# Memory attention placed between the carry products, a new order of the own block's steps, and the third expert index made early

### What does this kernel compute?

```python
z = rms_norm(h) @ w_in                   # q_r, k_r, v_r, g_r, u_s5, q_m, gates
ret = retention(rope(q_r), rope(k_r), v_r); ret = ret * rsqrt(mean(ret*ret)) * silu(g_r)
ssm = s5(u_s5, ...)                      # diagonal scan, gelu, glu
k_m, v_m = split(rms_norm(mem) @ w_mem_kv)
scores = einsum("bshd,bmhd->bhsm", q_m, k_m) * MEM_HEAD_DIM ** -0.5
mattn = einsum("bhsm,bmhd->bshd", softmax(scores), v_m)
merged = sig(gate_r)*(ret @ w_branch_ret) + sig(gate_s)*(ssm @ w_branch_s5) + sig(gate_m)*(mattn @ w_branch_mem)
h = h + merged @ w_out
# PEER, 8 heads x 16 experts of 16384
q = rms_norm(h) @ w_q; s = einsum("thcd,hcnd->thcn", q, keys)
s_top, i_top = top_k(s, 16)
cand_s = s_top[...,0,:,None] + s_top[...,1,None,:]; cand_i = i_top[...,0,:,None]*128 + i_top[...,1,None,:]
s_fin, sel = top_k(cand_s, 16); idx = take(cand_i, sel); w = softmax(s_fin)
h = h + sum_k gelu(xt . u_exp[idx]) * w * v_exp[idx]
return rms_norm(h)
```

### What does the change do?

- The four attention steps move ahead: `ascore` and `anorm` to before and after `gm` 0 and 1, `aturn` after `gm` 2, `amix` after `gm` 5. `u` 7 and `uturn` come before them.
- Their tiles (`psc`, `p_t`) leave the region `m` for a region of their own, `attention` (8 KB a partition). The room comes from the scratch that the dynamic DMAs have in SBUF, cut from 16384 to 8192 bytes a partition. `uq` and `skip` move too, so two waits on the token tiles go.
- ScalarE now writes the high parts of the turned retention output and of the attention output (`ret_hl`, `mo_hl`). VectorE only subtracts.
- The own block's steps, the `low` steps among them, have a new order.
- In `sel` the third index of each head gets a computation of its own and a semaphore count of its own. Before, it came with indices 3 to 8 after the search over 50 pairs. The second one is now computed from the integer indices.

```diff
-    ("uturn",), ("state", 6), ("k", 7), ("gm", 2), ("gm", 3), ("gm", 4), ("v", 7), ("gm", 5), ("gm", 6), ("gm", 7), ("bu", 0), ("gate", 0),
-    ("gate", 1), ("q", 7), ("bu", 1), ("gate", 2), ("gate", 3), ("qkturn", 1), ("qkturn", 0), ("ascore", 0), ("ascore", 1), ("score",), ("g", 7),
-    ("aturn", 0), ("aturn", 1), ("mix",), ("amix",), ("gate", 4), ("rturn",), ("y",), ("gate", 5), ("br", 0, 2), ("glu",), ("br", 0, 1),
+    ("lturn", 2), ("lturn", 3), ("v", 5), ("u", 5), ("v", 6), ("u", 6), ("u", 7), ("k", 5), ("uturn",), ("k", 6), ("ascore", 0), ("ascore", 1), ("state", 5), ("gm", 0), ("gm", 1),
+    ("state", 6), ("k", 7), ("gm", 2), ("aturn", 0), ("aturn", 1), ("gm", 3), ("gm", 4), ("v", 7), ("gm", 5), ("amix",), ("gm", 6), ("gm", 7), ("gate", 0), ("bu", 0),
+    ("gate", 1), ("q", 7), ("bu", 1), ("gate", 2), ("qkturn", 1), ("qkturn", 0), ("gate", 3), ("score",), ("g", 7),
+    ("mix",), ("gate", 4), ("rturn",), ("y",), ("gate", 5), ("glu",), ("br", 0, 2), ("br", 0, 1),
...
-BASE, LIMIT = 16512, 229344
+BASE, LIMIT = 8320, 229344
...
-    psc = at("m", 0, "psc", [P, MH, MEM])
-    p_t = at("m", 4096, "p_t", [P, 2 * MH, P])
+    psc = at("attention", 0, "psc", [P, MH, MEM])
+    p_t = at("attention", 4096, "p_t", [P, 2 * MH, P])
...
-                    if n % PK in (0, 1, 2, 8):
+                    if n % PK in (0, 1, 2, 3, 8):
...
+            elif k == "amix":
+                by_pe(act, s)
+                act.activation(mo_hl[:, :, 0, :], bank(s)[:, 0:SW].rearrange("p (a t) -> p a t", a=2), ACT.Copy).then_inc(mo_hi, 1)
+            elif k == "rturn":
+                by_pe(act, s)
+                act.activation(ret_hl[:, :, 0, :], bank(s).rearrange("p (h t) -> p h t", h=RH), ACT.Copy).then_inc(ret_hi, 1)
...
-                link(dve.tensor_copy(ret_hl[:, :, 0, :], src))
+                dve.wait_ge(ret_hi, 1)
                 out_done(s, tt(ret_hl[:, :, 1, :], src, ret_hl[:, :, 0, :], ALU.subtract))
...
-                out_done(s, pair_out(mo_hl[:, :, 0, :], mo_hl[:, :, 1, :], src))
+                dve.wait_ge(mo_hi, 1)
+                out_done(s, tt(mo_hl[:, :, 1, :], src, mo_hl[:, :, 0, :], ALU.subtract))
...
+                tt(first_row, by_row[:, 0:1], by_col[:, 1:2], ALU.is_ge)
+                tt(row_wins, by_row, by_col, ALU.is_ge)
+                tt(step, row_code[:, 0:1], col_code[:, 1:2], ALU.subtract)
+                link(tt(steps, row_code, col_code, ALU.subtract))
+                stt(idx[:, PK * hd + 1:PK * hd + 2], step, first_row, col_code[:, 1:2], ALU.mult, ALU.add).then_inc(idx_ready, 1)
+                link(tt(steps, steps, row_wins, ALU.mult))
+                link(tt(steps, steps, col_code, ALU.add))
+                link(tt(step, steps[:, 1:2], steps[:, 0:1], ALU.subtract))
+                stt(idx[:, PK * hd + 2:PK * hd + 3], step, first_row, steps[:, 0:1], ALU.mult, ALU.add).then_inc(idx_ready, 1)
...
-    nc = bacc.Bacc("TRN2", target_bir_lowering=False, num_devices=1)
+    nc = bacc.Bacc("TRN2", target_bir_lowering=False, num_devices=1, dynamic_dma_scratch_size=8192)
```

More of the change, by code:

```diff
@@ L145 @@
     ("v", 3), ("memrow",), ("v", 4), ("k", 4), ("mv",), ("mk",), ("state", 2), ("state", 3), ("u", 3), ("u", 4), ("lturn", 0), ("lturn", 1), ("state", 4),
[2 rows of a table removed]
-    ("gate", 1), ("q", 7), ("bu", 1), ("gate", 2), ("gate", 3), ("qkturn", 1), ("qkturn", 0), ("ascore", 0), ("ascore", 1), ("score",), ("g", 7),
-    ("aturn", 0), ("aturn", 1), ("mix",), ("amix",), ("gate", 4), ("rturn",), ("y",), ("gate", 5), ("br", 0, 2), ("glu",), ("br", 0, 1),
-    ("br", 0, 0), ("br", 1, 2), ("br", 1, 1), ("gturn", 0), ("br", 1, 0), ("out_half", 0), ("gturn", 1), ("out_half", 1), ("out", 0), ("out", 1), ("hturn", 0), ("hturn", 1), ("wq", 0), ("score2", 0), ("wq", 1), ("score2", 1), ("wq", 2),
[2 rows of a table added]
+    ("gate", 1), ("q", 7), ("bu", 1), ("gate", 2), ("qkturn", 1), ("qkturn", 0), ("gate", 3), ("score",), ("g", 7),
+    ("mix",), ("gate", 4), ("rturn",), ("y",), ("gate", 5), ("glu",), ("br", 0, 2), ("br", 0, 1),
+    ("br", 0, 0), ("br", 1, 2), ("gturn", 0), ("br", 1, 1), ("br", 1, 0), ("out_half", 0), ("gturn", 1), ("out_half", 1), ("out", 0), ("out", 1), ("hturn", 0), ("hturn", 1), ("wq", 0), ("score2", 0), ("wq", 1), ("score2", 1), ("wq", 2),
     ("score2", 2), ("wq", 3), ("score2", 3), ("sel", 0), ("xe",), ("wq", 4), ("score2", 4), ("wq", 5), ("score2", 5), ("wq", 6), ("score2", 6),
@@ L159 @@
     ("x", 5), ("own_low",), ("s5", 4), ("k", 4), ("mk",), *low(("gate", 0), 0, 4), ("mtab", 0), ("mtab", 1), ("x", 6), ("mtab", 2),
[L160 to L166, removed]
+    *low(("gate", 1), 0, 4), ("x", 7), ("cs", 7), *low(("gate", 2), 0, 4), ("k", 5), ("uturn",), *low(("gate", 3), 0, 4), ("ascore", 0), ("ascore", 1), ("k", 6),
+    ("gm", 0), ("gm", 1), ("anorm",), *low("q", 0, 2), ("k", 7), ("gm", 2), ("gm", 3), ("gm", 4), *low("q", 2, 4), ("gm", 5), ("amix",), ("gm", 6), ("gm", 7),
+    ("carry",), *low("g", 0, 3), ("scan", 0), *low("g", 3, 4), *low(("gate", 4), 0, 3), ("q", 7), ("scan", 1), ("unturn", 1),
+    ("score",), *low(("gate", 4), 3, 4), *low(("gate", 5), 0, 3), ("g", 7), *low(("gate", 5), 3, 4), *low(("br", 0), 0, 1), ("mix",), ("retained",), *low(("br", 0), 1, 3), ("rturn",), ("y",), *low(("br", 0), 3, 4), *low(("br", 1), 0, 3), ("glu",), ("br", 0, 2), *low(("br", 1), 3, 4),
+    ("br", 0, 1), *low(("out", 0), 0, 1), ("br", 0, 0), *low(("out", 0), 1, 2), ("br", 1, 2), ("gturn", 0), ("br", 1, 1), *low(("out", 1), 0, 1), ("br", 1, 0),
+    *low(("out", 1), 1, 2), ("gturn", 1), *low(("out", 0), 2, 4), *low(("out", 1), 2, 4), ("out", 0), ("out", 1), ("hturn", 0),
     ("hturn", 1), ("sel", 0), ("xe",),
@@ L174 @@
     ("v", 4), ("mv",), ("u", 3), ("u", 4), ("lturn", 0), ("lturn", 1), ("lturn", 2), ("lturn", 3), ("v", 5), ("u", 5), ("v", 6), ("u", 6),
-    ("u", 7), ("v", 7), ("gate", 0), ("state", 6), ("gate", 1), ("gate", 2), ("gate", 3), ("qkturn", 1), ("qkturn", 0), ("ascore", 0),
-    ("ascore", 1), ("anorm", 0), ("anorm", 1), ("g", 7), ("aturn", 0), ("aturn", 1), ("mix",), ("gate", 4), ("y",), ("gate", 5), ("glu",), ("gturn", 0), ("gturn", 1),
+    ("u", 7), ("ascore", 0), ("ascore", 1), ("anorm", 0), ("anorm", 1), ("aturn", 0), ("aturn", 1), ("v", 7), ("amix",), ("gate", 0), ("state", 6), ("gate", 1), ("gate", 2), ("qkturn", 1), ("qkturn", 0), ("gate", 3), ("g", 7), ("mix",), ("gate", 4), ("rturn",), ("y",), ("gate", 5), ("glu",), ("gturn", 0), ("gturn", 1),
     ("hnorm",), ("wq", 0), ("wq", 1), ("score2", 1), ("wq", 2), ("score2", 2), ("wq", 3), ("score2", 3), ("sel", 0), ("xe",),
@@ L282 @@
 LAST_IN_BANK = {MAIN.bank[s]: s for s in MAIN.no}
-BASE, LIMIT = 16512, 229344
+BASE, LIMIT = 8320, 229344
 REGIONS = (("w", NSLOT * 16384), ("stage", STAGE * 2048), ("xf", 8192), ("xn", 8192), ("nh", 12288), ("kd", 4096), ("v", 4096),
            ("u", HB * 1024), ("lam", 8192), ("m", 14336), ("e", 8192), ("con", 4 * (CON_KEPT + 1)), ("bbar", 2048),
-           ("rope", 4096), ("cs", 2048), ("t", 4096), ("km", 2048), ("vm", 2048), ("small", 2560), ("own_cs", 512))
+           ("rope", 4096), ("cs", 2048), ("t", 4096), ("km", 2048), ("vm", 2048), ("small", 2560), ("own_cs", 512), ("attention", 8192))
 AT = {}
@@ L370, in build_program @@
     gm_junk = at("bbar", 0, "gm_junk", [P, 4, CARRIED], BF16)
-    uq = at("xf", 0, "uq", [P, HALF])
+    uq = at("attention", 4096, "uq", [P, HALF])
     um = at("nh", 4096, "um", [P, 2, 2, P])
     memory_q = at("cs", 0, "memory_q", [P, 2, P])
-    skip = at("xf", 2048, "skip", [P, 2, P])
+    skip = at("bbar", 1024, "skip", [P, 2, P])
     qkr = at("nh", 0, "qkr", [P, 2, HALF])
@@ L418, in build_program @@
     rest_of = at("m", 11008, "rest_of", [P, NCAND])
-    early = at("m", 11264, "early", [P, 6])
+    early = at("m", 11264, "early", [P, 14])
+    by_row, by_col, row_code, col_code, steps, row_wins = (early[:, 2 * i:2 * i + 2] for i in range(6))
+    first_row, step = early[:, 12:13], early[:, 13:14]
     junk = at("lam", 0, "junk", [P, 2, D])
@@ L468, in build_program @@
     max_ready, pinv_ready, anorm_done, mohl_ready, merged_done = sem("max_ready"), sem("pinv_ready"), sem("anorm_done"), sem("mohl_ready"), [sem(f"merged_done{i}") for i in range(2)]
+    ret_hi, mo_hi = sem("ret_hi"), sem("mo_hi")
     q0_full, q0_out, s0_full = sem("q0_full"), sem("q0_out"), sem("s0_full")
@@ L692, in _ @@
                 for n in range(PK * s[1], PK * s[1] + PK):
-                    if n % PK in (0, 1, 2, 8):
-                        pool.wait_ge(idx_ready, 4 * s[1] + (0, 1, 2, 8).index(n % PK) + 1)
+                    if n % PK in (0, 1, 2, 3, 8):
+                        pool.wait_ge(idx_ready, 5 * s[1] + (0, 1, 2, 3, 8).index(n % PK) + 1)
                     if n >= NBUF:
@@ L790, in _ @@
                 else:
-                    for part in ("k", "v", "u"):
-                        by_pe(act, (part, OWN - 1))
                     copy_out(s, uq[:, :], rs(b))
@@ L1596, in _ @@
```

(13 more changed lines are left out.)

### What did one profiled run look like?

The page is one execution under the profiler, slowest core; times in us unless marked ns, Lnnn a source line. Parts: engine busy times, 40 slices in busy tenths (PEclk is TensorE's granted clock), DMA queues, the critical chain, the costliest instruction groups (busy, mean ns, idle before and its releaser), DMA issues.

```text
span 655.8 us, 6514 instructions; the slowest of 8 cores (647.9 to 655.8 us)
## 1 busy us (share of the span) xinstructions
PE 515.8 (79%) x2054; PEld 261.5 (40%) x2054; DVE 451.3 (69%) x1175; ACT 164.3 (25%) x379; POOL 169.6 (26%) x179
## 2 busy tenths in 40 slices
PE   3999999999999898868758757748639649659765
PEld 1464586464454378623323223223213214224222
DVE  4968989798889965296593584593594494394444
ACT  4865742001142012222121120120120121021112
POOL 0025100003300013344425225325225325224300
PEclk9999999999999999987879889879778789788898
DMA  8995378354997949999999999999999999999992
GB/s 236 321 315 192 129 254 265 105 196 147 318 337 274 268 165 323 319 339 336 346 343 333 330 341 331 343 341 332 341 340 335 342 335 341 340 331 341 345 336 98
DMA packets 34594, 191.90 MB, mean 293 GB/s; under 512 B 3968, under 2 KB 4224, under 8 KB 17280
## 3 DMA queue, kind: packets, MB, share of 16 engines
q0 software_dynamic: 18432, 134.23, 60.3%
q1 hardware_dynamic: 15696, 56.66, 26.3%
q10 hardware_dynamic: 432, 0.61, 0.3%
HBM read 190.95 MB, written 0.52 MB: 292 GB/s over the span
## 4 chain that ended last, share of the span: by engine, by line
PE 41%; DMA 24%; DVE 20%; issue 11%; ACT 3%; POOL 1%; SPq 0%; POOLq 0%; DVEq 0%; ACTq 0%
DMA rows<-in_experts,idx 22%; PE main L962 10%; PE main L919 8%; PE main L920 8%; PE main L921 8%; PE main L1163 4%; DVE junk L1650 3%; DVE wf L1283 2%; DMA x_turned<-in_x_turned 1%; DVE match L1636 1%; DVE match L1637 1%; DVE chosen L1638 1%; POOL rows L699 1%; PE misc L943 1%; PE misc L1179 1%
## 5 line engine op out<-in xcount | busy, mean ns | idle before, releaser
L962 PE MATMUL main<-rows,diag 128*128 128x512 f32 x508 | 264.6, 684 | 110.3 <-ACT diag L726 110.3
L1650 DVE CUSTOM_DVE_ANT_0 junk<-rows,x_expert 128x1024 f32<-128x1024 f32 x128 | 154.0, 1224 | 124.9 <-DMA rows<-in_experts,idx 124.6
L962 PEld LDWEIGHTS main<-rows,diag 128*128 128x128 f32 x508 | 110.0, 221 | 265.0 <-issue 134.2
L699 POOL DMA_INDIRECT rows<-in_experts,idx x128 | 139.1, 1087 | 247.9 <-PE main L962 202.3
L919 PE MATMUL main<-w,x_turned 128*128 128x512 bf16 (+1 forms) x192 | 68.3, 356 | 12.6 <-DVE w L1279 9.9
L920 PE MATMUL main<-w,x_turned 128*128 128x512 bf16 (+1 forms) x192 | 68.3, 356 | 0.0
L921 PE MATMUL main<-w,x_turned 128*128 128x512 bf16 (+1 forms) x192 | 68.1, 355 | 0.0
L893 ACT ACTIVATE gel<-hid 128x4 f32<-128x4 f32 (+2 forms) x37 | 7.6, 205 | 237.6 <-DVE hid L1650 237.6
L1283 DVE TENSOR_TENSOR wf<-wf 128x1024 bf16<-128x1024 f32 x44 | 56.7, 1370 | 0.3
L726 ACT ACTIVATE diag<-con,fac 128x128 f32<-128x128 f32 x127 | 41.1, 391 | 8.3 <-DVE fac L1237 7.8
L643 POOL TENSOR_SCALAR stat<-stat 128x1 f32<-128x1 f32 (+2 forms) x11 | 5.3, 482 | 126.8 <-ACT x_rows L745 55.6
(11 more groups left out here) (363 smaller groups left out, 594.0 us busy)
## 6 DMA issues: line engine op xcount, KB each, us to landing
wf<-in_weights SPq DMA_DIRECT2D x44, 512.0 KB, 7.7
wf<-in_weights SPq DMA_DIRECT2D x4, 2048.0 KB, 9.6
stage<-in_weights SPq DMA_DIRECT2D x20, 256.0 KB, 9.7
x_turned<-in_x_turned SPq DMA_DIRECT2D x8, 512.0 KB, 8.2
x_rows<-in_x_rows SPq DMA_DIRECT2D x8, 512.0 KB, 10.1
more_stage<-in_weights SPq DMA_DIRECT2D x12, 256.0 KB, 9.4
apart<-in_weights SPq DMA_DIRECT2D x4, 512.0 KB, 6.4
rows<-in_experts,idx POOLq DMA_INDIRECT x128, 21.2
```

The costliest lines, as they stand in the source:

```text
L699: pool.indirect_dma_start(buf[n % NBUF][:, :], None, ins["experts"], bass.IndirectOffsetOnAxis(idx[:, n:n + 1], 0)).then_inc(got[n % NBUF] ...
L962: mm = pe.matmul(sum_ps[j][:, :], diag[:, n % 8, :], buf[n % NBUF][:, D + j * HALF:D + (j + 1) * HALF], start=False, stop=n == LAST - 1)
L1650: dve.tensor_tensor_reduce(junk[:, n % 2, :], buf[n % NBUF][:, 0:D], xe[:, :], 1.0, 0.0, ALU.mult, ALU.add, hid[:, n:n + 1]).then_inc(dott ...
```

### What were the times without the change?

| what | value |
|---|---|
| median of three runs | 654.54 us |
| profiled execution, its own time | 657.89 us |
| span of its slowest core (core 1) | 655.8 us |
| spans of the eight cores | 647.9 to 655.8 us |
| PE, DVE, ACT, POOL busy over the span | 515.8, 451.3, 164.3, 169.6 us |
| low parts of weights, L1283, from 170 to 232 us | 24 of 1.38 us each |
| maxima of the attention scores, L1520 | 2 of 0.68 us each |
| gathers: queue q0 | 134.23 MB, 60.3% of 16 engines' span |
| gather, median from issue to landing (L699) | 21.2 us |
| gather, longest from issue to landing | 27.1 us |
| DMA from 230 to 242 us | share 0.35, 146 GB/s |
| DMA from 242 to 300 us | share 0.97, 320 GB/s |
| DMA from 300 to 650 us | share 0.97, 331 GB/s |
| granted TensorE clock, 0 to 290 us | 1.00 |

### What did the forecast say?

Gathers keep the DMA full from about 242 us to the end, so only their start can move, behind nearly full VectorE and TensorE. 654.5 - 2.3 (front) - 1.0 (third index) = 651.2 us, range 647.5 to 655.5 us.

### Faster or slower?

Run time went up by 0.58%.

The changed kernel is slower. Its median is 659.27 us over seven runs, against 655.10 us for the kernel before (seven runs, on the same chip); the ratio is 1.0058, with a 95% interval of 1.0033 to 1.0083. One of the seven executions of the changed kernel was in a slow state with a low clock on one die (692.55 us); the ratio leaves it out, and by the ratio the loss is 3.8 us. The profiled execution took 657.81 us, and its slowest core (core 5) has a span of 655.9 us. That is hardly longer than the 655.8 us of before, but the profiled execution of before (657.89 us) was slower than all seven of that kernel, and that of after was one of the faster ones. So the two traces are compared by stage, core by core.

A forecast was written before the change was run, and what follows sets the result against it.

The forecast's parts named there:

- Moving attention takes nothing off TensorE and can only close its gap of 3.0 us from 210 to 230 us: Front before the gathers: TensorE's work stays; VectorE only runs less late, which can close TensorE's 3.0 us of idle time.
- VectorE has 4.7 us free among the carry products, and so can take attention there: From 150 to 170 us, taken to be the carry products: VectorE has 4.7 us free, TensorE none.
- The front gets 2.3 us shorter: Before the first gathers: 2.8 us of VectorE relief against 3.4 us of idle time, counted as 2.3 us gained.
- The third index gains 1.0 us: Start of the gathers: the third issues near 242 us instead of 247.1, closing a DMA gap of about 1 us.
- The scratch may limit the gathers in flight: Gathers: half of over 8 in flight still fills DMA; opposing case: 0.04 us a gather lost, 5 us, 656.5 us total.

### Why was the prediction wrong?

The prediction was 651.2 us, a gain of 3.3 us, with 647.5 to 655.5 us as its range. Measured were 659.27 us against 655.10 us: a loss of 4.2 us.

**The main cause.** In the new order TensorE has to wait for VectorE around the first carry products. VectorE makes four low pieces of gate 3 (5.05 us) ahead of the maxima of the attention scores and ahead of the read of k 6. In the kernel before, TensorE ran `u` 7 between `k` 5 and `k` 6, VectorE made the same pieces meanwhile and was 3.3 us early. Now `u` 7 runs before `k` 5: VectorE is idle for 5.7 us ahead of k 5, and late behind it. So TensorE waits 2.0 us for a bank of the scores and 0.5 to 0.9 us for k 6's keys, two waits that the kernel before did not have. A third one of 1.4 us, at a carry product, is as long as the one that it had there at `bu`. At the first or the second of these waits the granted clock fell from 2.4 to 1.2 GHz for some microseconds on five of the eight cores, which made the stage another 1.6 to 2.7 us longer on those. Two cures show that VectorE's lateness is what TensorE waits for. With k 7 given to TensorE between two carry products and VectorE's steps put to match, the waits fell to 0.3 us, the clock stayed up on all cores, and the kernel took 652.77 us, 0.27% under the kernel before. With TensorE's order left alone and two of the four low pieces moved behind the maxima, the wait for the bank fell to 0.2 us, the clock stayed up, and the kernel took 655.37 us, level with the kernel before (655.33 us). That the new place of `u` 7 made VectorE late is read off the two timelines; no run put `u` 7 back.

The points of the prediction, one by one:

- *Moving attention takes nothing off TensorE and can only close its gap of 3.0 us from 210 to 230 us.* The first half was right: TensorE was busy for 515.5 us, with 515.8 before. The gap in that window shrank to 1.4 us, but the window holds other steps after the change. From the first gate copy to the first gather the time fell by 3.1 us and TensorE's idle time by 1.2 us (from 4.2 to 3.1 us); the rest is work, attention's own above all, that now stands in front.
- *VectorE has 4.7 us free among the carry products, and so can take attention there.* This is the step that failed. The 4.7 us were read from 150 to 170 us, and the carry products of the kernel before start from 132.3 to 147.6 us. From 130 to 150 us VectorE had 2.8 us free, and a sum over a window says nothing of when it is free. The scores came at 131 us, in the middle of 5.05 us of low pieces, in a stage whose banks form a ring of three. The prediction did not look at 120 to 150 us, where all the steps in question stand, nor at the loss of `u` 7 as cover. It put new waits there at nothing; the change made TensorE's waits in this stage 3.9 to 4.3 us, where there had been 1.4 us.
- *The front gets 2.3 us shorter.* From the last `u_all` copy to the first gather it got 2.2 us longer on the cores whose clock stayed up and 3.8 to 4.8 us on the others. Without the waits, in the kernel with k 7 moved, it is 1.7 us shorter. So the size was not far off, but only for an order of steps that the change did not have, and half of the idle time saved there (1.2 of 2.4 us) lies among the carry products, where the prediction expected nothing.
- *The clock.* The prediction had no term for it. In the kernel before it was 1.00 up to 290 us, and new waits were not thought of. With them it was 0.50 from 135 to 140 us on core 5, whose clock fell at the end of 2.0 us of idle time; core 1, after 2.0 and 0.9 us, kept it at 1.00. The Trainium skill, TensorE: Matmul & The Clock Gate, section "A second HAM failure mode: psum-queue depth-cycling", says that frequent short idle times of TensorE between groups of products, as it goes through its PSUM banks, make the clock swing between its two levels. The trace agrees in part: on five cores the clock fell once at such idle time and came back, on three it did not fall.
- *The third index gains 1.0 us.* It gained nothing that shows. With the selection and the smaller scratch alone the kernel took 654.54 us, with 654.69 before (ratio 1.0000, 0.9987 to 1.0012). The third gather did start 4.7 us sooner. The fourth was then the one to wait, as VectorE, with its added operations, makes the indices behind it 0.9 us later, and 20 us after the first gather the same 5.4 MB had moved in both. That the later pace of the gathers then decides is only argued.
- *The scratch may limit the gathers in flight.* It was rightly dismissed: with the selection and the halved scratch alone the longest landing on the slowest core was 27.5 us, with 27.1 before, and from first to last gather the median core took 379.9 us, with 379.1 before. No run halved the gathers in flight, so whether half of them would still keep the DMA full is not shown.

One idea fell on the way too. With the attention steps alone put back at their old place the kernel still took 656.64 us (ratio 1.0027), because k 6's keys then came 3.2 us late, held by the same four pieces, and the clock fell on all eight cores. That is about half of the loss (the changed kernel's ratio is 1.0058). With three of these pieces also moved behind k 6 it took 653.85 us (ratio 0.9973). So the place of attention alone does not make the loss, and the gain that the new order can have does not need it.

### What carries over to other kernels?

Free time of an engine, summed over a window, is not room for a step. Make sure first that the window holds the steps in question. Look at what that engine does at the moment when the step's input is ready, and at which banks the other engine needs next. When steps are reordered, ask for each product that moves away what ran beside it: here 5 us of VectorE work had been hidden by one product, and held TensorE up when that product went elsewhere. A new wait of TensorE can cost more than its length: here the clock fell with it on five of eight cores, and on eight cores the slowest one counts.

### What did the runs show of the hardware?

- With nearly the same waits, in one execution of one program, the clock fell on five cores and not on three. On three cores it fell about the end of a wait of 2.0 us: the eight products behind it took 0.96 to 1.02 us instead of 0.60. On two it fell only at the next wait, of 0.9 us, or up to 1.1 us behind it. On the other three it stayed at 1.00 after waits of 1.9 to 2.0 and 0.9 us. About one wait of 3.1 to 3.2 us it fell on all eight. In the kernels whose longest wait in this stretch was 1.7 us or less it fell on none. The stage with the shorter waits grew by 1.6 to 1.7 us on the two cores where the clock was low for 3.4 us, and by 2.5 to 2.7 us on the three where it was low for 6.8 us.
- With the scratch of the dynamic DMAs cut from 16384 to 8192 bytes a partition, gathers of 1 MB still took up to 27.5 us to land, at a pace of one in 3.0 us (379.9 us over 127). By these two numbers about nine were in flight at most, an estimate. No run went below 8192 bytes.
